# The ones-matmul of each norm is issued inside the first tile of the following phase

### What does this kernel compute?

```python
def rms_norm(x, g, eps=1e-6):
    y = x * lax.rsqrt(jnp.mean(x * x, axis=-1, keepdims=True) + eps)
    return y * g

for l in range(2):
    h = h + 0.5 * swiglu(rms_norm(h, ffn_norm1[l]), ffn1_wi[l], ffn1_wo[l])
    h = h + mix_l(rms_norm(h, mix_norm[l]))      # l = 0: convolution and mLSTM; l = 1: two attentions
    h = h + 0.5 * swiglu(rms_norm(h, ffn_norm2[l]), ffn2_wi[l], ffn2_wo[l])
    h = h + sigmoid(rms_norm(h, ple_norm[l]) @ ple_wg[l]) * (p[l] @ ple_wp[l])
y = rms_norm(h, final_norm)
```

### What does the change do?

`gemm` gets an argument `norm`. The first pair of blocks of such a phase is written out ahead of the loop (where the phase has a loop), and in its first tile the norm's matmul is issued ahead of contraction step `k == 5`. Eight of the nine norms are moved (0 to 7); norm 8, after which no phase comes, stays. The order on the other engines is not changed.

```diff
@@ gemm
-        def gemm(name, rhs, ready, after=None):
+        def gemm(name, rhs, ready, after=None, norm=None):
...
+            def pair(i, first=False):
+                for s in range(2):
+                    e.wait_ge(S(f"w_split{s}"), i + (p.n0 // 2 + 2))
...
+                        for k in range(kn_):
+                            if first and t == 0 and k == 5:
+                                norm_sum(norm)
+                            need = ready(tile, k) if s == 0 else None
+                            if need:
+                                e.wait_ge(S(need[0]), need[1])
...
+            n = p.nb // 2
+            if after:
+                for i in range(n):
+                    pair(i, first=norm is not None and i == 0)
+            else:
+                if norm is not None:
+                    pair(0, first=True)
+                with e.Fori(0 if norm is None else 1, n) as i:
+                    pair(i)
@@ the calls
-                gemm(("up", n, c), xin, x_of(m) if c == 0 else no_wait)
+                gemm(("up", n, c), xin, x_of(m) if c == 0 else no_wait, norm=None if c else m)
...
-        norm_sum(0)
         ffn(0, 0)
-        norm_sum(1)
...
-        gemm("glu", xin, x_of(1))
+        gemm("glu", xin, x_of(1), norm=1)
...
-        norm_sum(2)
         ffn(1, 2)
-        norm_sum(3)
...
+                 norm=4 * l + 3)
...
         ple(0)
-        norm_sum(4)
         ffn(2, 4)
-        norm_sum(5)
...
-        gemm("qk0", xin, x_of(5))
+        gemm("qk0", xin, x_of(5), norm=5)
...
-        norm_sum(6)
         ffn(3, 6)
-        norm_sum(7)
         ple(1)
         norm_sum(8)
```

More of the change, by code:

```diff
@@ new lines, in pair @@
+            def pair(i, first=False):
+                for s in range(2):
+                    e.wait_ge(S(f"w_split{s}"), i + (p.n0 // 2 + 2))
+                    off = 0
+                    for tile, kn_ in enumerate(p.ks):
+                        t = s * p.T + tile
+                        u = t % 2
+                        e.wait_ge(S("tile_evacuated"), i * (2 * p.T) + (p.t0 + t - 2 + 1 + CR_EVAC))
+                        for k in range(kn_):
[4 more added lines that the diff above has]
+                                e.wait_ge(S(need[0]), need[1])
+                            a, b = off + k * P, off + (k + 1) * P
+                            r, q = rhs(tile, k)
+                            for hf in range(2):
+                                x0, x1 = hf * HALF, (hf + 1) * HALF
+                                mm = mm3(ps[:, 2 * u + hf, 0:HALF], wr[s][:, a:b], wl[s][:, a:b],
+                                         r[:, x0:x1], q[:, x0:x1], k == 0, k == kn_ - 1)
+                        off += kn_ * P
+                        mm.then_inc(S("tile_done"), 1)
+                        if after:
+                            after(2 * p.T * i + t)
@@ L645, in ple @@
                  else (pr[:, k, :], pl[:, k, :]),
-                 lambda tile, k: ("x_ready", KD * (4 * l + 3) + k + 1) if tile == 0 else ("p_split", l + 1))
+                 lambda tile, k: ("x_ready", KD * (4 * l + 3) + k + 1) if tile == 0 else ("p_split", l + 1),
+                 norm=4 * l + 3)
         ple(0)
-        norm_sum(4)
         ffn(2, 4)
-        norm_sum(5)
-        gemm("qk0", xin, x_of(5))
+        gemm("qk0", xin, x_of(5), norm=5)
         gemm("v0", xin, no_wait)
```

### What does the profiler show before the change?

One profiled execution on the slowest core, in us unless ns is written; L12 is line 12 of the kernel. 1 busy time (PEld: TensorE's weight loads), 2 busy tenths in 40 slices (PEclk: granted clock), 3 DMA queues, 4 the chain that ended last, 5 costly groups with the idle time before them and its releaser, 6 DMA issues.

```text
span 2818.5 us, 44745 instructions
## 1 busy us (share of the span) xinstructions
PE 2658.3 (94%) x18322; PEld 2484.3 (88%) x18322; DVE 928.5 (33%) x1558; ACT 826.6 (29%) x998; POOL 811.0 (29%) x206
## 2 busy tenths in 40 slices
PE   6999999897889999999999999998899799999997
PEld 6999999894589999999999999996355599999997
DVE  3211225785733211224321122212544432202234
ACT  4321223213114312223432223212343433312232
POOL 3333333220023333333333333331000033333332
PEclk9999999997789999999999999998877699999998
DMA  3222213310112122222222212323211022222122
GB/s 141 74 85 89 89 61 107 69 75 30 39 71 75 71 78 90 78 74 95 75 86 78 90 70 80 112 103 132 82 60 45 0 75 76 77 93 82 67 83 71
DMA packets 66891, 220.39 MB, mean 78 GB/s; under 512 B 14007, under 2 KB 31287, under 8 KB 51195
## 3 DMA queue, kind: packets, MB, share of 16 engines
q1 hardware_dynamic: 50448, 199.49, 20.3%
q10 hardware_dynamic: 16362, 19.81, 2.5%
HBM read 207.95 MB, written 11.33 MB: 78 GB/s over the span
## 4 chain that ended last, share of the span: by engine, by line
issue 53%; PE 31%; POOL 10%; DVE 3%; ACT 1%; POOLq 0%; DMA 0%; DVEq 0%; ACTq 0%
POOL wl L389 10%; PE ps L399 8%; PE ps L401 8%; PE ps L400 8%; PE ps L744 2%; PE ps L698 1%; PE ps L754 1%; DVE tiny L1658 1%; PE ps L673 0%; PE ps L721 0%; PE ps L720 0%; DVE rows L1652 0%; PE ps L765 0%; PE ps L775 0%; PE ps L719 0%
## 5 line engine op out<-in xcount | busy, mean ns | idle before, releaser
L389 POOL TENSOR_TENSOR wl<-raw,wr 128x2048 fp32r<-128x2048 f32 (+2 forms) x200 | 807.2, 4036 | 1978.7 <-ACT wr L806 1978.7
L399 PE MATMUL ps<-xr,wr 128*128 128x288 f32 x4096 | 1225.6, 299 | 14.6 <-DVE kT L1241 8.0
L400 PE MATMUL ps<-xl,wr 128*128 128x288 f32 x4096 | 1215.9, 297 | 0.0
L401 PE MATMUL ps<-xr,wl 128*128 128x288 f32 x4096 | 1211.4, 296 | 0.0
L399 PEld LDWEIGHTS ps<-xr,wr 128*128 128x128 f32 x4096 | 775.9, 189 | 18.6 <-issue 12.8
L401 PEld LDWEIGHTS ps<-xr,wl 128*128 128x128 f32 x4096 | 778.8, 190 | 0.0
L400 PEld LDWEIGHTS ps<-xl,wr 128*128 128x128 f32 x4096 | 777.0, 190 | 1.1
L806 ACT ACTIVATE wr<-raw 128x2048 fp32r<-128x2048 f32 (+1 forms) x200 | 351.8, 1759 | 369.6 <-PE ps L401 296.3
L400 PE MATMUL ps<-hl,wr 128*128 128x288 f32 x1408 | 415.3, 295 | 0.0
L401 PE MATMUL ps<-hr,wl 128*128 128x288 f32 x1408 | 415.0, 295 | 0.0
L399 PE MATMUL ps<-hr,wr 128*128 128x288 f32 x1408 | 413.2, 293 | 0.0
(11 more groups left out here) (305 smaller groups left out, 1757.5 us busy)
## 6 DMA issues: line engine op xcount, KB each, us to landing
raw<-in_up SPq DMA_DIRECT2D x88, 1024.0 KB, 4.8
raw<-in_down SPq DMA_DIRECT2D x32, 768.0 KB, 4.3
raw<-in_mixin SPq DMA_DIRECT2D x24, 1024.0 KB, 4.8
raw<-in_down SPq DMA_DIRECT2D x32, 640.0 KB, 3.8
raw<-in_ple SPq DMA_DIRECT2D x16, 640.0 KB, 3.8
raw<-in_mixout SPq DMA_DIRECT2D x8, 1024.0 KB, 4.9
kc<-in_kc SPq DMA_DIRECT2D x32, 256.0 KB, 3.5
vc<-in_vc SPq DMA_DIRECT2D x32, 256.0 KB, 3.6
```

The source lines that it names most:

```text
L389: e.tensor_tensor(wl[s][:, 0:p.width], raw[s][:, 0:p.width], wr[s][:, 0:p.width].bitcast(F32), ALU.subtract).then_inc(S(f"w_split{s}"), 1)
L399: e.matmul(out, wrt, xrt, start=first, stop=False)
L400: e.matmul(out, wrt, xlt, start=False, stop=False)
L401: return e.matmul(out, wlt, xrt, start=False, stop=last)
```

### What were the times without the change?

| | |
|---|---|
| time, median of 3 | 2809.83 us (2806.58 to 2815.65) |
| span of the profiled execution | 2818.5 us |
| TensorE matmul, busy | 2658.3 us (94%) |
| TensorE weight load, busy | 2484.3 us (88%) |
| VectorE, ScalarE, GpSimd, busy | 33%, 29%, 29% |
| GpSimd's split of the weights (L389) | 200 times, 4036 ns mean, 10% of the chain that ended last |
| ScalarE's rounding of the weights (L806) | 200 times, 1759 ns mean |

### What did the forecast say?

It took TensorE, streaming weights, to bound these boundaries. Gains of 2 and 0.7 us against losses of 3 x 1.7, 2 x 1 and 2.2 us gave +6.6 us, halved to +3.5 us: 2813 us, range 2802 to 2823.

### What happened to the run time?

The kernel needs nearly the same time, 0.32% less.

| | before | after | ratio, 95% interval |
|---|---|---|---|
| first comparison, 5 runs each | 2809.83 us | 2800.87 us | 0.9968 (0.9953 to 0.9984) |
| second comparison, 12 runs of after, 23 of before | 2810.65 us | 2803.85 us | 0.9982 (0.9969 to 0.9995) |

The change makes the kernel faster, by 9.0 us the first time and 6.8 us the second. Executions of one and the same kernel differ more here than their ratio does: in the second comparison before ran between 2801.3 and 2813.5 us, after between 2797.8 and 2807.0 us.

The account below looks back on a forecast made before the run.

Parts of the forecast that it names:

- That the norm itself comes later, and the second block's weights behind it: At norm 5, the second block's split ends near 1790.9, TensorE idles there instead, half clock returns: a 2.2 us loss.
- The start: At norm 0, ahead of the first phase: moving the norm should win 2 us.
- Norm 1: At the boundary of norm 1: moving it should win 0.7 us, stated without a working.
- Norms 2, 4 and 6: After these norms the first operand comes late; the norm lands 1 to 3 us later, losing 1.7 us each in the sum.
- Norms 3 and 7: At these boundaries longer new idle time brings the half clock back, losing about 1 us each.
- The sum and its halving: All boundary terms together give +6.6 us; half is taken, +3.5 us, since later waits may swallow some.
- The strongest way to the other side: Splits keep up, most idle and half-clock time goes: 2 to 3 us at eight places, 2792 us; faster by over 0.3%: 0.14.

### Why was the prediction wrong?

The measured cause of the gain is the first two norms. With them alone moved the kernel took 2802.0 us against 2810.4 us; with the other six alone it took 2815.3 us. The whole change took 2800.9 us against 2809.8 us, and 2803.9 us against 2810.7 us in a second comparison. Of the 8.4 us that the first two give alone, 5.4 us are seen in the traces at their own stretches. The prediction said 2813 us, 2802 to 2823, no measurable change; the kernel became 0.3% (0.2% the second time) faster.

What failed is the sum. It gave norms 0 and 1 a gain of 2.7 us where the traces show 5.4 us, it charged the other six 9.3 us where they took 4.5 us, and it had no term for how much time TensorE spends at half clock in the long stretches of small, waiting matmuls in the mixers (`mix_l`), with which the larger part of the gain goes.

- **That the norm itself comes later, and the second block's weights behind it: right.** At norm 5 it said that the split ends just after TensorE wants it, that TensorE idles there instead, and that the half clock comes back, for a loss of 2.2 us. The trace after shows 3.68 us of waiting gone, 6.33 us of waiting for the split come, the granted clock at 0.50 again, and 2.4 us lost. With norms 2, 4, 5 and 6 left between the phases the kernel took 2800.1 us, 3.7 us less than with all eight moved.
- **The start: right in kind, too small.** It gave norm 0 a gain of 2 us; the stretch up to the first `down` phase became 3.3 us shorter. TensorE's first product began at 21.50 us in place of 26.53 us, before the sum of squares was complete. A part came back here too: TensorE waited 1.27 us for the split of the second block, where it had not waited before.
- **Norm 1: 0.7 us forecast, without a working, and 2.1 us measured; the half clock behind the old wait was left out.** TensorE waited 2.41 us ahead of this norm in every trace that has it between the phases. In one of the three the granted clock stayed at 1.00, and the stretch took 119.6 us against 118.8 us with the norm moved: 0.8 us, about what was forecast. In the other two the clock behind the wait was 0.69 and 0.50, and the stretch took 121.0 and 122.1 us. The move also made the root on ScalarE hardly later, though the norm's matmuls began 1.7 us after the last addition in place of 0.1 us. Before the change ScalarE loaded a function table for 1.28 us directly ahead of this root, until 460.64 us, with the root at 460.66 us, 2.4 us after the last addition ended at 458.24 us. After it the load ran from 456.94 us, partly beside the norm's matmuls, and the root began at 458.66 us, 2.8 us after the last addition ended at 455.82 us. So the root was 0.4 us later against the additions.
- **Norms 2, 4 and 6: right sign, too large.** Forecast 1.7 us each, measured 1.2 us at 2, 0.7 us at 6, and 0.9 us at 3 and 4 together, a row that varies by over 1 us between executions. At norm 4 the split ended 16.2 us after the first `xl` began and 14.6 us before, so the split came later, as forecast; but the norm's matmuls inside the stream took 1.13 us and not 2.29 us, which gives a part back.
- **Norms 3 and 7: wrong sign for 7.** It charged 1 us each for a new wait at the half clock. The new wait is there (3.9 us for `pl` at norm 3), but the granted clock at norm 7 is 1.00 where it was 0.50, and it falls only to 0.72 later in the phase. Norm 7 gained 0.7 us in the mean of five traces, though only 0.1 us in one of them. One trace alone has norm 3 moved and norm 4 not: 294.4 us for the stretch of both, against 294.1 us with neither moved.
- **The sum and its halving.** The terms gave +6.6 us and were halved to +3.5 us. The stretches measure -5.4 us at norms 0 and 1 and +4.5 us at 2 to 7, together -0.9 us: the gains were taken at half their size and the losses at twice. That alone would still be "no measurable change".
- **What was not in the sum at all: time at half clock in the mixers.** The 52 runs of the kernel before reached a mean granted clock of 0.949 or more 9 times and lay at 0.944 or 0.945 37 times; the 17 runs after reached it 11 times and never lay that low. At a clock of 0.949 to 0.950 before took 2801.4 us and after 2801.1 us, and at 0.947 before took 2804.5 us and after 2806.8 us, so at an equal clock there is no gain to be seen. In two traces of the kernel before one stretch of the first mixer took 140.8 us at a clock of 0.68 and 134.6 us at 0.73. So of the 7 to 9 us about 1 us is made at the boundaries, and the rest goes with less time at half clock elsewhere. It goes with the first two norms: with them between the phases 46 of 64 executions, over two kernels, lay at 0.944 or 0.945, with them moved 1 of 41, over three kernels. (With them moved and the blocking described below forced, it was 4 of 12.) By what way moving them changes the clock in a mixer that runs later stays open; no experiment here changes the clock alone.
- **The strongest way to the other side,** the splits keeping up and 2792 us, is not what happened: TensorE waited 8.7 us for splits behind the start, where it had waited 1.0 us.

Blocking of VectorE by GpSimd was a theory for the gain: two VectorE operations on four rows of gate values, held up while GpSimd splits weights, make 8.1 us of the difference between the two first traces. For the medians it finds no support. In the trace with the last six norms moved these operations were not blocked, and that kernel took 2815.3 us; in a second trace of the kernel before they were not blocked either. How many of the timed executions were blocked is not known.

### What carries over to other kernels?

Hoisting work into a neighbour's stream pays where the idle time in front of it is longer than what comes back behind it. At the start of this kernel the first product began 5.0 us earlier and 1.3 us of waiting came back at the second block; at norm 5, where the second block's weights hang behind the result, 3.7 us of waiting went and 6.3 us came, with the half clock. Decide it place by place: here the first two of eight places alone gave 8.4 us and the other six alone cost 4.9 us. Before reading a difference of two traces, compare two traces of the same kernel, and sort the runs by mean granted clock.

### What did the runs show of the hardware?

- A VectorE addition over 4 x 576 elements took 0.50 us beside no split and 4.87 us when it began 0.06 us after GpSimd's subtraction of 4.62 us; two fills of 0.54 us that fell inside a split in the kernel after were not held up. With two operations blocked in this way by a change of their order the kernel took 2815.5 us in place of 2803.9 us.
- Which of those two instructions begins first changes from execution to execution of one kernel, by half a microsecond (-0.06 and +0.47 us in two traces), and the phase around them takes 76.0 or 67.9 us.
- The matmuls of the ones product take 1.13 us inside the stream at full clock, 2.29 us after a wait, at half clock, and 1.24 us after a wait of 2.41 us behind which the clock stayed full.
- The same wait of 2.41 us at the same place was followed by a granted clock of 1.00, 0.69 and 0.50 in three executions.
- Where in a kernel TensorE runs at half clock is not fixed by the kernel: two executions of the kernel before spent the same stretch at 0.68 and 0.73. The Trainium skill (TensorE: Matmul & The Clock Gate, section "Part 1: The HAM clock gate") says of one kernel that 6, 11 or 14 of its first matmuls ran cold in different runs; the traces here agree in kind.
